# Stick-breaking queries and keys projected straight into turned form

**Profile.** The page is one execution under the profiler, slowest core; times in us unless marked ns, Lnnn a source line. Parts: engine busy times, 40 slices in busy tenths (PEclk is TensorE's granted clock), DMA queues, the critical chain, the costliest instruction groups (busy, mean ns, idle before and its releaser), DMA issues.

```text
span 718.2 us, 10226 instructions
## 1 busy us (share of the span) xinstructions
PE 647.9 (90%) x3631; PEld 341.9 (48%) x3631; DVE 229.4 (32%) x739; ACT 176.0 (25%) x483; POOL 109.8 (15%) x181
## 2 busy tenths in 40 slices
PE   8999999999998869798999999999899996968796
PEld 6887654433333313133888887545433332313232
DVE  0035761751222112012222455652752122202012
ACT  3126651122102102021333344552021110202101
POOL 8200000042112202020820000000222210202200
PEclk9999999999999989899999999999999999989899
DMA  8898665979999999999999515265599999999996
GB/s 290 243 292 215 216 254 218 406 298 421 422 420 422 421 422 423 419 409 362 349 268 276 171 60 164 84 282 224 244 402 420 422 421 421 422 422 423 419 400 218
DMA packets 85561, 234.86 MB, mean 327 GB/s; under 512 B 16400, under 2 KB 57360, under 8 KB 66064
## 3 DMA queue, kind: packets, MB, share of 16 engines
q1 hardware_dynamic: 85520, 234.32, 86.6%
HBM read 233.25 MB, written 1.05 MB: 326 GB/s over the span
## 4 chain that ended last, share of the span: by engine, by line
PE 63%; DMA 20%; DVE 6%; SPq 6%; ACT 2%; issue 2%; DVEq 0%
PE bank L995 19%; DMA ring<-in_moe_w_up_dram 17%; PE bank L1304 13%; PE bank L1154 8%; PE bank L1225 4%; PE bank L1355 3%; PE bank L1347 3%; SPq L655 3%; DMA arena<-in_moe_w_down_dram 2%; SPq L652 2%; PE bank L1059 2%; PE bank L918 2%; PE bank L1079 1%; PE bank L1233 1%; PE bank L1047 1%
## 5 line engine op out<-in xcount | busy, mean ns | idle before, releaser
L1304 PE MATMUL bank<-ring,arena 128*32 128x512 f32 x640 | 133.0, 655 | 28.6 <-DMA ring<-in_moe_w_up_dram 27.8
L995 PE MATMUL bank<-ring,h_transposed 128*128 128x256 f32 x640 | 142.2, 381 | 0.3 <-DMA ring<-in_ev_w_in_dram 0.3
L995 PEld LDWEIGHTS bank<-ring,h_transposed 128*128 128x128 f32 x640 | 120.2, 190 | 19.5 <-issue 3.4
L1304 PEld LDWEIGHTS bank<-ring,arena 128*32 128x32 f32 x640 | 32.9, 119 | 93.1 <-issue 55.4
L1994 DVE COPY arena<-bank 128x256 f32<-128x256 f32 x16 | 6.8, 425 | 217.2 <-ACT arena L1590 216.9
L1304 PE MATMUL bank<-arena 128*32 128x512 f32 x384 | 63.0, 626 | 3.3 <-DMA arena<-in_moe_w_up_dram 3.3
L1590 ACT ACTIVATE arena<-bank 128x256 f32<-128x256 f32 x16 | 6.1, 384 | 229.3 <-PE bank L1304 229.3
L1355 PE MATMUL bank<-arena 128*128 128x512 f32 x112 | 51.8, 605 | 9.9 <-ACT arena L1606 9.9
L1154 PE MATMUL bank<-ring,o_transposed 128*128 128x512 f32 x128 | 59.5, 604 | 0.3 <-DVE o_transposed L1745 0.3
L1225 PE MATMUL bank<-x_res,arena 128*128 128x512 f32 x128 | 58.0, 596 | 0.9 <-DVE arena L1975 0.6
L840 POOL TENSOR_SCALAR arena<-iota_slots,arena 128x128 f32<-128x128 f32 x64 | 52.9, 837 | 3.4 <-POOL arena L836 3.0
(11 more groups left out here) (254 smaller groups left out, 819.5 us busy)
## 6 DMA issues: line engine op xcount, KB each, us to landing
ring<-in_moe_w_down_dram SPq DMA_DIRECT2D x32, 1024.0 KB, 19.1
ring<-in_moe_w_gate_dram SPq DMA_DIRECT2D x30, 1024.0 KB, 17.5
ring<-in_moe_w_up_dram SPq DMA_DIRECT2D x30, 1024.0 KB, 19.6
arena<-in_moe_w_gate_dram SPq DMA_DIRECT2D x18, 1024.0 KB, 17.3
arena<-in_moe_w_up_dram SPq DMA_DIRECT2D x18, 1024.0 KB, 19.3
ring<-in_od_w_in_dram SPq DMA_DIRECT2D x11, 1024.0 KB, 11.8
ring<-in_ev_w_in_dram SPq DMA_DIRECT2D x8, 1024.0 KB, 11.3
ring<-in_moe_w_gate_dram SPq DMA_DIRECT2D x16, 512.0 KB, 6.5
```

The costliest lines, as they stand in the source:

```text
L995: return T.matmul(bank[units[0] % 2][:, t * UC:(t + 1) * UC], hT[:, k, t * P:(t + 1) * P], w[:, k, :], start=start, stop=(k == KD - 1), sk ...
L1304: last = T.matmul(bank[0][g * TILE:(g + 1) * TILE, :], xt[:, k, g * TILE:(g + 1) * TILE], w, start=(k == 0), stop=(k == KD - 1))
```

**Timings so far.**

| | before |
|---|---|
| time, median of 3 runs | 719.46 us (719.24 to 939.23) |
| profiled execution, its time and span | 719.91 us, 718.2 us |
| PE busy | 647.9 us (90%), 3631 instructions |
| PEld busy | 341.9 us (48%) |
| DVE, ACT, POOL busy | 229.4, 176.0, 109.8 us |
| granted PE clock, mean | 0.976 |
| HBM read | 233.25 MB, 326 GB/s over the span |
| chain that ended last | PE 63%, DMA 20%, DVE 6%, SPq 6% |
| PE busy from 8.70 to 46.10 us | 36.54 of 37.40 us, clock 1.00 |
| DMA share from 8.70 to 46.10, 85 to 130, 165 to 340 us | 0.95, 0.60, 1.02 |

**Computes.**

```python
def even_mixer(x, norm_g, w_in, q_norm, k_norm, sink, w_out):
    proj = rms_norm(x, norm_g) @ w_in            # 1024 -> 2304
    qa, ka, va, qb, kb, vb = _split(proj, EVEN_WIDTHS)
    qa = rms_norm(qa.reshape(b, s, A_HEADS, HEAD_DIM), q_norm)
    ka = rms_norm(ka.reshape(b, s, A_KV_HEADS, HEAD_DIM), k_norm)
    oa = banded_attention(qa, ka, va, A_WINDOW, _alibi_slopes(A_HEADS), sink)
    ob = stick_breaking_attention(qb, kb, vb)    # reshaped to 8 heads of 64
    return x + jnp.concatenate([oa, ob], axis=-1) @ w_out

def stick_breaking_attention(q, k, v):           # per block of 128 queries
    z = jnp.einsum('bqhd,bkhd->bhqk', qi, k) / math.sqrt(d)
    log_keep = jnp.where(mask, jax.nn.log_sigmoid(-z), 0.0)
    suffix = lax.cumsum(log_keep, axis=3, reverse=True) - log_keep
    a = jnp.where(mask, jnp.exp(jax.nn.log_sigmoid(z) + suffix), 0.0)
    return jnp.einsum('bhqk,bkhd->bqhd', a, vf)

def rms_norm(x, g):
    return x * lax.rsqrt(jnp.mean(x * x, axis=-1, keepdims=True) + EPS) * g
```

**Modification.** Units 3 to 6 are projected with a 128-column piece of the weights stationary and the 256 tokens of `hT` moving, so their result has the head dimension in the partitions. The two turns `qb` and `kb` are left out. The 1/rms now belongs to a column, not a partition: after unit 3, DVE makes two 128x128 diagonals of 1/rms, PE multiplies them by a stationary `ones`, which gives in every partition a row of the 256 values, and DVE copies it to SBUF (in room of tables written later). DVE drains each of the four units by one operation that multiplies by the scale and by that row, into `qT` and `kT`. DVE's list has the rows ahead of the drain of unit 3.

```diff
@@ -110,12 +110,16 @@
     return ("unit", u, "act")
 
 
+def direct_unit(u):
+    return ("unit", u, "direct")
+
+
 def dve_unit(u, heads=4):
     return ("unit", u, "dve", heads)
 
 
 ORDER = (
-    [act_unit(3), act_unit(4), act_unit(5), ("turn", "qb"), act_unit(6), act_unit(7), ("turn", "kb")] +
+    [direct_unit(3), ("rows",), direct_unit(4), direct_unit(5), direct_unit(6), act_unit(7)] +
     step(0, 0, dve_unit(2, 2)) +
     step(0, 1, dve_unit(0)) +
     step(0, 2, dve_unit(1), ("turn", "ka")) +
@@ -193,7 +197,6 @@
         a, b = a + 2, b + 2
 
 
-T_QB_A, T_QB_B = turns_before("qb")
 T_QC_A, T_QC_B = turns_before("qc")
 T_IN_A, T_IN_B = turns_before("in")
 T_POS = turns_before("pos")[0]
@@ -388,6 +391,8 @@
         blk = carve(8)
         csm = carve(4)
         gates = carve(NT, 8, 3)
+        rstd_rows = ctab.rearrange("p t a b n -> p (t a b n)")
+        rstd_diag = cmask.rearrange("p t a b n -> p (t a b n)")
 
         assert at[0] <= tables_at
         at[0] = side_at
@@ -457,6 +462,7 @@
         y_act, y_dve = two("y_ready_act"), two("y_ready_dve")
         loop_act = two("batch_chain_act")
         loop_dve, loop_pool = two("batch_chain_dve"), two("batch_chain_pool")
+        rows_in, rows_full = sem("rstd_diagonals_ready"), sem("rstd_rows_full")
         stored = sem("stored")
 
         def cols(a, u):
@@ -471,8 +477,8 @@
 
 
         DST = ({0: (half_pairs(stage[1], 0), None), 1: (half_pairs(stage[1], 1), None),
-                2: (by_head(stk[0]), vsm[0]), 3: cols(stage[1], 0), 4: cols(stage[1], 1),
-                5: cols(stage[0], 0), 6: cols(stage[0], 1), 7: cols(vbig, 0), 8: cols(vbig, 1)},
+                2: (by_head(stk[0]), vsm[0]), 3: (qT[0][:, 0:2, :], 0.125), 4: (qT[0][:, 2:4, :], 0.125),
+                5: (kT[:, 0:2, :], 1.0), 6: (kT[:, 2:4, :], 1.0), 7: cols(vbig, 0), 8: cols(vbig, 1)},
                {0: (by_head(cols(stage[0], 0)), None), 1: (by_head(cols(stage[0], 1)), None),
                 2: (by_head(cols(stage[1], 0)), None), 3: (by_head(cols(stage[1], 1)), None),
                 4: cols(vbig, 0), 5: cols(vbig, 1),
@@ -480,10 +486,10 @@
                 8: None, 9: (by_head(stk[0]), vsm[0]), 10: (by_head(stk[1]), vsm[1])})
 
 
-        TURNS = {"qa": (1, None, (0, 1)), "ka": (2, "b", (2,)), "qb": (1, None, (3, 4)), "kb": (0, None, (5, 6)),
+        TURNS = {"qa": (1, None, (0, 1)), "ka": (2, "b", (2,)),
                  "qc": (0, None, (0, 1)), "kc": (1, None, (2, 3)), "qd": (0, None, (6, 7)),
                  "ks": (2, "a", (9,)), "kw": (3, "b", (10,))}
-        TDST = {"qa": (qT[1], qk_g[:, 0:1]), "ka": (kTp[0], qk_g[:, 1:2]), "qb": (qT[0], 0.125), "kb": (kT, None),
+        TDST = {"qa": (qT[1], qk_g[:, 0:1]), "ka": (kTp[0], qk_g[:, 1:2]),
                 "qc": (qT[0], qk_g[:, 2:3]), "kc": (kT, qk_g[:, 3:4]), "qd": (qT[1], qk_g[:, 4:5]),
                 "ks": (kTp[0], qk_g[:, 6:7]), "kw": (kTp[1], qk_g[:, 7:8])}
 
@@ -992,6 +998,9 @@
                 w = ring[:, slot_of(n), :].rearrange("p (k c) -> p k c", k=KD)
 
                 def chunk(t, k, start):
+                    if who == "direct":
+                        return T.matmul(bank[units[0] % 2][:, t * S:(t + 1) * S], w[:, k, t * P:(t + 1) * P],
+                                        hT[:, k, :], start=start, stop=(k == KD - 1), skip_group_check=first)
                     return T.matmul(bank[units[0] % 2][:, t * UC:(t + 1) * UC], hT[:, k, t * P:(t + 1) * P],
                                     w[:, k, :], start=start, stop=(k == KD - 1), skip_group_check=first)
 
@@ -1016,8 +1025,9 @@
                             last = chunk(t, k, k == 0)
                 last.then_inc(pr_full, 1)
                 units[0] += 1
-                nd[who] += 1
-                drains.append((pr_act if who == "act" else pr_dve, nd[who]))
+                by = "act" if who == "act" else "dve"
+                nd[by] += 1
+                drains.append((pr_act if who == "act" else pr_dve, nd[by]))
                 drained[layer, u] = drains[-1]
 
             def operands(kind, i, j):
@@ -1042,6 +1052,8 @@
                     pe.wait_ge(sc_free, 2 * n)
                 if n in FIRST_USE:
                     turned()
+                if n == 0:
+                    pe.wait_ge(*drained[0, 6])
                 for i in range(2):
                     q, k = operands(PAIRS[layer][j][0], i, PAIRS[layer][j][1])
                     T.matmul(bank[4 + i][:, 0:P], q[:, 0:P], k[:, 0:P], start=True, stop=True)
@@ -1173,6 +1185,12 @@
                 for what, *arg in ORDER[layer]:
                     if what == "unit":
                         project(layer, arg[0], arg[1])
+                    elif what == "rows":
+                        pe.wait_ge(rows_in, NT)
+                        for t in range(NT):
+                            last = T.matmul(bank[6][:, t * P:(t + 1) * P], ones[:], rstd_diag[:, t * P:(t + 1) * P],
+                                            start=True, stop=True)
+                        last.then_inc(rows_full, 1)
                     elif what == "gates":
                         by_halves(7, hT, w_gd, GATES)
                     elif what == "gate_sums":
@@ -1523,7 +1541,7 @@
                         act.wait_ge(pr_full, unit[0] + 1)
                         if arg[1] == "dve":
                             squares(arg[2])
-                        else:
+                        elif arg[1] == "act":
                             dst = DST[layer][arg[0]]
                             v = bank[unit[0] % 2][:]
                             if dst is None:
@@ -1666,9 +1684,9 @@
                 V.tensor_reduce(red[:, :, 0:heads], sq[:, :, 0:heads, :], AX, ALU.add).then_inc(ms_ready, 1)
                 b = bank[unit[0] % 2][:].rearrange("p (t h d) -> p t h d", t=NT, h=4)
                 dst, rest = DST[layer][u]
-                if u in ((0, 1), (6, 7))[layer]:
-                    dve.wait_ge(ta_full, (T_QB_A, T_QC_A)[layer])
-                    dve.wait_ge(tb_full, (T_QB_B, T_QC_B)[layer])
+                if layer and u in (6, 7):
+                    dve.wait_ge(ta_full, T_QC_A)
+                    dve.wait_ge(tb_full, T_QC_B)
                 if heads < 4:
                     dve.wait_ge(rstd_ready, 2 * layer + 1)
                     v = bank[unit[0] % 2][:].rearrange("p (t c) -> p t c", t=NT)[:, :, heads * DH:]
@@ -1814,7 +1832,21 @@
                     if what == "unit":
                         if arg[1] == "dve":
                             normed_unit(layer, arg[0], arg[2])
+                        elif arg[1] == "direct":
+                            dst, scale = DST[layer][arg[0]]
+                            dve.wait_ge(pr_full, unit[0] + 1)
+                            V.scalar_tensor_tensor(out=dst, in0=bank[unit[0] % 2][:].rearrange("p (j s) -> p j s", j=2),
+                                                   scalar=scale, in1=rstd_rows.unsqueeze(1).broadcast_to([P, 2, S]),
+                                                   op0=ALU.mult, op1=ALU.mult).then_inc(pr_dve, 1)
                         unit[0] += 1
+                    elif what == "rows":
+                        dve.wait_ge(consts, N_CONST_A)
+                        dve.wait_ge(rstd_ready, 1)
+                        for t in range(NT):
+                            V.tensor_scalar(rstd_diag[:, t * P:(t + 1) * P], ident[:], rstd[:, t:t + 1], None,
+                                            ALU.mult).then_inc(rows_in, 1)
+                        dve.wait_ge(rows_full, 1)
+                        chain(V.tensor_copy(rstd_rows, bank[6][:, 0:S]))
                     elif what == "gates":
                         half(2)
                     elif what == "gate_sums":
```

**Forecast.** TensorE was taken to bound the kernel up to the first scores matmul. Row matmuls of 0.45 us less 2.63 us of transposes and copy gave -2.2 us, so 717.3 us, range 716.3 to 718.9 us.

**Outcome.** The edit hardly moved the run time (-0.35%).

| | before | changed |
|---|---|---|
| median | 719.54 us | 716.93 us |
| lowest and highest | 718.12 to 939.23 us | 716.69 to 717.67 us |
| profiled execution, span | 718.2 us | 715.3 us |
| PE busy, instructions | 647.9 us, 3631 | 646.9 us, 3619 |
| DVE, ACT busy | 229.4, 176.0 us | 231.9, 171.6 us |

The ratio is 0.9965 with a 95% interval of 0.9958 to 0.9972: a gain of 0.35%, 2.0 to 3.0 us. (The single 939.23 us is an execution that the comparison leaves out.)

The account below looks back on a forecast made before the run.

Parts of the forecast that it names:

- A unit with the weights stationary costs the same: TensorE's projection units: a turned unit multiplies as many stationary and moving pieces as before, so its 7.00 us stays unchanged.
- The transposes and the exposed copy: Ahead of the first scores: both groups of eight transposes and the VectorE copy go, 0.88 and 1.75 us, together 2.63 us.
- The row matmuls: On TensorE's path after unit 3: two fp32 matmuls of 128 columns with `ones` stationary add 0.45 us, without a wait.
- The shift lasts to the end: Behind the first scores: the 2.2 us last, as the weight queue's slots and the stretch bound by transfers come earlier too.
- The way to slower: Turned units 0.5 us slower in each of four, plus a drain or row matmuls waited for by 0.7 us: 720.0 us.
- the sum: TensorE's path up to the first scores: 0.45 us added less 2.63 us removed, -2.2 us.

**Why the prediction was right, and what it left out.**

The forecast was 717.3 us, a gain of 2.2 us; the medians came out 2.61 us apart (716.93 against 719.54 us), and 2.59 us apart when repeated on another occasion (717.13 against 719.72 us).

**The main cause.** TensorE is the limit up to the first scores, and the change takes 2.63 us out of its path and puts 0.44 us in: from the end of the first projection unit to the first scores matmul the trace has 30.26 us before and 28.07 us after, 2.19 us less. Of the 2.63 us, 0.88 us came back with only the keys projected in the new form (the queries' transposes), and 1.70 us with only the queries (the keys' transposes, their copy and the wait for it).

**A unit with the weights stationary costs the same.** Held: 6.91 us in each form. The 7.00 us that the prediction read was a mean over three units, of which the first, begun from a standstill, took 7.16 us; as the prediction left the time of a unit unchanged, this cancels in its sum. On this the Trainium skill, "TensorE: Matmul & The Clock Gate", section "Part 2: What happens when you issue a matmul", says that a weight load is timed by its columns and is pulled ahead while another matmul runs, and that a matmul is timed by the columns that stream through. By that rule a swap of the operands that keeps both counts changes nothing, and the trace agrees: weight loads of 190 ns on average and 6.91 us for 32 instructions in either form.

**The transposes and the exposed copy.** Put at 0.88 us for the queries and 1.75 us for the keys; returned alone, they cost 0.88 and 1.70 us. The keys' share was twice the queries', because the copy of the turned keys stood between TensorE and the scores. It went away not because the new drain is shorter (it takes as long as the copy, 0.69 us in the timeline) but because the values' unit now lies behind the last key unit: with these two units exchanged, the scores began 0.87 us after the last key unit, and the kernel took 718.06 us. The same page of the Trainium skill, "TensorE: Matmul & The Clock Gate", section "Part 4: PE-mode transpose", says that a transpose on TensorE puts its result in PSUM and a copy is needed behind it. That copy is what cost extra here, 0.70 us beside 0.89 us of transposes.

**The row matmuls.** Put at 0.45 us on the path, measured 0.44 us. Done four times over they took 1.78 us in the trace and the kernel 1.29 us longer. Their operands were ready 3 us ahead, but that only means that they wait for nothing; on the engine that is the limit they still cost their length.

**The shift lasts to the end.** Held. In eight traces whose first scores came between 43.49 and 46.12 us, the experts of layer 0 began their gather 94.05 to 94.14 us later and the span ended 671.7 to 672.1 us later. The weight queue still waits 38.4 us behind the output projection matmuls; it starts earlier with them, at 92.40 instead of 95.12 us.

**The way to slower.** It needed slower units and a drain waited for; neither occurred. VectorE waited about 6 us for each next unit.

**What the sum left out.** It had no term for the first scores matmuls, which cost about 0.07 us less where they need not wait, and none for the start; the medians show about 0.4 us more than the 2.19 us. The end of the first unit lay anywhere from 14.82 to 15.87 us in eight traces: 15.32 to 15.87 us in the six traces where the first unit has the new form, 15.86 and 14.82 us in the two with the old one. Both intervals of the ratio, 2.0 to 3.0 us and 1.6 to 3.0 us, hold 2.19 us. But the 0.4 us came twice, while with only the keys in the new form, with only the queries, and with the row matmuls left out the medians agree with the chain within 0.1 us. Whether they are scatter or a small true gain at the start or near the end stays open.

**What to carry to other kernels.**

Where a projection's result is wanted turned, swapping the stationary and the moving operand gave it at the same price here (6.91 us a unit), where the counts of 128-column stationary pieces and moving columns stayed the same. What can be saved is the transposes on the limiting engine (0.88 us a pair of units here) and, where their user waits for it, the copy behind them with the wait around it (0.84 us here). A scale by token then becomes one by column: a row spread over the partitions by a matmul against ones cost 0.44 us once and let the drain scale for nothing. Put a unit that nobody waits for between the last drained unit and its user, and for changes of 0.1% look at distances in the chain from a common event beside the medians: the medians alone put the changed kernel and the one without row matmuls at the same time.

**What the runs showed of the hardware.**

- The start scatters, the rest hardly does. The first unit began from 7.68 to 8.96 us in eight traces: in the kernel before, TensorE waited 0.26 us for its weights; in the seven others the transposes of x, right ahead of it, took from 1.76 to 2.90 us in the chain. From the first scores on, 94 us repeated to 0.1 us.
- Behind a wait the first matmuls add a little more to the chain, but they are not longer. The timeline has the first scores at 0.49 us before the change, where they waited for a copy, and after it, where they followed another matmul at once:

```profile
46.12 0.49 PE L1047 MATMUL bank<-arena 64*128 64x128 f32 x4 [0.88 <-DVE arena L1640]
43.42 0.49 PE L1059 MATMUL bank<-arena 64*128 64x128 f32 x4
```

  In the second case they began 0.07 us ahead of the modelled end of the matmul before them, 43.49 us, and the chain counts only the 0.42 us behind it. It is so in all eight traces: 0.49 us in the chain in the three kernels with a wait there, 0.42 us in the five without.
- A drain of 128x512 from PSUM with two multiplications, the second by a row broadcast from SBUF, took 0.69 us in the timeline, as the plain copy.
